# Half of the attention output projection moved into the attention rounds of a two-layer transformer step

## The chip, the cores and the metric

The kernel runs on one core of one Trainium2 chip. The metric is the device time of one execution in microseconds (us), the median of three runs. The engines named here are TensorE (PE in the rows; PEld is its weight load), VectorE (DVE), ScalarE (ACT), GpSimd (POOL) and the DMA queue of SyncE (SP). Each runs its own list of instructions strictly in order and waits on semaphores for the others.

## The reference

Two trunk layers are run over 576 tokens (512 of a prompt and 8 x 8 new tokens of eight sequences with a past). Cut to the part that matters here, one layer is:

```
y_conv = conv_module(glu_in)                  # 256 channels
o_att  = attention(q, kv, gates)              # 512 channels, 8 heads of 64: block scores, selected, window
y_pool = pool_mixer(u_pool)                   # 256 channels
mix = concatenate([y_conv, o_att, y_pool], -1) @ w_out + b_out      # 1024 x 1024
h = layer_norm(ALPHA * h + mix, ln1_g, ln1_b)
h = layer_norm(ALPHA * h + ffn(h), ln2_g, ln2_b)
```

Layer 0 has a dense gated FFN, layer 1 a mixture of eight experts. The line with `w_out` is the output projection that the change is about: half of its input channels (convolution and pool) do not come out of the attention.

## The kernel before, in words

Activations lie channel by token: 1024 channels are 8 tiles of 128 partitions, each 576 tokens wide; `h` is the residual, `yt` holds the concatenated input of the output projection (tiles 0 and 1 convolution, 2 to 5 attention, 6 and 7 pool). Some products are made in three parts for accuracy: an operand is split into a high part (a ScalarE copy to the type fp32r) and a low part (VectorE subtracts the high part from the whole), and TensorE adds high x high, high x low and low x high.

**The order of a layer**, written out by hand for each engine: input projections, convolution and pool, block compression (products `cmp0`, `cmp1`), the products `pm` and `pw` that fill `yt` tiles 6, 7, 0 and 1, then the attention, the output projection, the norm and the FFN.

**The attention** is a pipeline of 24 units (`units`): for each of four query tiles two halves of the heads, each with two branches w = 0 and 1 (prompt units), and between them sample units for the eight sequences. In round u, TensorE first waits until the weighted probabilities of unit u-3 are ready (`p_ready`), transposes them (`turn`, lines 1574 to 1582), computes scores of unit u between these (`scores`, lines 1539 to 1561) and multiplies with the values (`add_values`, lines 1594 to 1607). VectorE in its round u adds the biases to the scores of unit u and takes their maxima (`block_max`, `head_max`, lines 1072 to 1104), makes the softmax factors of unit u-2 (`sums`, lines 1117 to 1137), weighs its probabilities (`weigh`, lines 1145 and 1151: the last one signals `p_ready`), and in odd rounds copies a finished output (`out`, lines 1160 and 1165). ScalarE does the exponentials of unit u-1 (lines 762 to 772) and copies the transposes of unit u-3 out of PSUM (line 738). So VectorE's round u needs the scores that TensorE writes in its round u, and TensorE's round u+1 needs the weights that VectorE makes in its round u.

**PSUM** has eight banks. During the attention, scores go round a ring of four (0 to 3, `score_bank` and `score`), transposes use two (4, 5) and outputs two (6, 7). The two head scores of a step take two banks of the ring at once, and TensorE waits until both are free.

**The output projection** comes after the last round. ScalarE and VectorE split the eight tiles of `yt` (lines 796 and 1197); then product `o{m}` for each of eight output tiles is 8 x 3 x 2 = 48 matmuls of 128 x 288 (line 1644), 384 in a layer. VectorE adds each to `h` (line 1200) and sums for the norm (line 928). `h` was scaled and given the bias by ScalarE in rounds 4 to 11 (line 789). The weights are eight pieces of 128 x 1024, one for each product, held in four slots: the first four are loaded by SP after `cmp1` (line 427), split by ScalarE in rounds 16 to 19 (line 727) and by VectorE in rounds 17 to 20 (line 1111); the others follow as slots come free.

## Time and profile before

| | us |
|---|---|
| median of three runs | 1971.54 (1970.88 to 1973.59) |
| the profiled execution, its own time | 1975.1 |
| its span in the trace | 1973.6 |
| TensorE busy | 1788.7 (91%) |
| VectorE busy | 1280.1 (65%) |
| ScalarE busy | 910.1 (46%) |

Times in the trace are counted from the start of the span. In layer 0 the attention rounds begin at 204 us on VectorE and the output projection begins at 373.7; in layer 1 it is 1063 and 1227.4. A busy TensorE is one that has an instruction in flight, which is not the same as one at its peak. PEclk is the clock granted to TensorE as a share of full speed; it has two levels, half and full, so a mean between them tells how long each held.

### The profile page before, as it was taken

Reading aid. Unit: us, or ns where it says so; the run is one execution under the profiler, and the core shown is the slowest. Engines: PE = TensorE matmul, PEld = TensorE weight load, DVE = VectorE, ACT = ScalarE, POOL = GpSimd, SP = SyncE. Lnnn points to the kernel's source line nnn. Section 1 sums busy time; section 2 is a strip of 40 time slices with the busy share of each in tenths; the row PEclk is TensorE's granted clock in tenths of the full one; section 3 lists DMA queues with packets and bytes.
Section 4 is the critical chain, followed back from the end, with each engine's and each line's share of the span. In section 5 each row is a group of like instructions: output and inputs, shape, how many; then the busy total and the mean of one; then the engine's idle time right before and its main releaser. Section 6 shows DMA issues by size and latency. Waiting matters only on the chain.

```text
span 1973.6 us, 27038 instructions
## 1 busy us (share of the span) xinstructions
PE 1788.7 (91%) x9941; PEld 1474.1 (75%) x9941; DVE 1280.1 (65%) x2119; ACT 910.1 (46%) x1205; POOL 51.1 (3%) x74
## 2 busy tenths in 40 slices
PE   5999778889999999998998888969999999999990
PEld 3777445779999999986775455947888888888880
DVE  4593567545454454453954676367888888888885
ACT  3021566324212212212104665047888888888872
POOL 0000000000000000000000000011000000000002
PEclk9999887799999999998998896989999999999995
DMA  6340111111222222233311011058999999999995
GB/s 248 110 129 1 64 43 33 33 64 44 86 86 86 86 85 84 68 127 109 110 37 65 22 33 61 9 224 323 379 377 374 373 381 377 380 380 379 379 377 207
DMA packets 70270, 337.10 MB, mean 171 GB/s; under 512 B 15778, under 2 KB 28770, under 8 KB 51042
## 3 DMA queue, kind: packets, MB, share of 16 engines
q1 hardware_dynamic: 61506, 308.42, 41.9%
q0 software_dynamic: 6800, 23.38, 3.4%
q10 hardware_dynamic: 1872, 4.06, 0.5%
q8 instruction: 59, 0.97, 0.2%
q14 instruction: 33, 0.27, 0.0%
HBM read 317.04 MB, written 22.85 MB: 172 GB/s over the span
## 4 chain that ended last, share of the span: by engine, by line
PE 83%; DVE 9%; ACT 3%; DMA 2%; issue 2%; SPq 0%; ACTq 0%; POOL 0%; DVEq 0%
PE ps L1644 26%; PE ps L1748 18%; PE ps L1430 15%; PE ps L1769 9%; PE ps L1576 2%; PE ps L1442 2%; PE ps L1474 2%; PE ps L1596 2%; PE ps L1546 1%; DMA w<-in_moe_gu 1%; DVE parena L937 1%; PE ps L1558 1%; ACT parena L738 1%; DVE parena L1145 1%; PE ps L1754 1%
## 5 line engine op out<-in xcount | busy, mean ns | idle before, releaser
L1430 PE MATMUL ps<-h,w 128*128 128x288 f32 x1024 | 254.4, 412 | 15.7 <-ACT h L645 15.7
L1430 PEld LDWEIGHTS ps<-h,w 128*128 128x128 f32 x1024 | 197.3, 193 | 72.0 <-issue 17.0
L727 ACT ACTIVATE w_high<-w 128x1024 fp32r<-128x1024 f32 x82 | 87.0, 1061 | 265.9 <-PE ps L1644 264.7
L1748 PE MATMUL ps<-mixed_high,hidden_low 128*128 128x512 f32 x576 | 190.3, 402 | 2.5 <-DVE hidden_low L1336 2.5
L1748 PE MATMUL ps<-h_high,hidden_low 128*128 128x512 f32 (+1 forms) x576 | 161.5, 359 | 0.6 <-DVE w_middle L1331 0.5
L1644 PE MATMUL ps<-h_high,w_low 128*128 128x288 f32 x672 | 143.9, 296 | 0.0
L1644 PE MATMUL ps<-h_low,w_high 128*128 128x288 f32 x672 | 143.9, 296 | 0.0
L1644 PE MATMUL ps<-h_high,w_high 128*128 128x288 f32 x672 | 143.9, 296 | 0.0
L840 ACT ACTIVATE mixed_high<-w 128x2048 fp32r<-128x2048 f32 x74 | 139.1, 1912 | 7.4 <-DMA w<-in_moe_gu 4.5
L1217 DVE TENSOR_TENSOR parena<-parena,ps 128x576 f32<-128x576 f32 x22 | 16.6, 755 | 186.2 <-PE ps L1644 182.3
L1644 PE MATMUL ps<-hidden_low,w_high 128*128 128x288 f32 x608 | 131.4, 297 | 0.0
L1748 PEld LDWEIGHTS ps<-mixed_high,hidden_low 128*128 128x128 f32 x576 | 109.7, 190 | 28.8 <-issue 2.6
L840 ACT ACTIVATE h_high<-w 128x2048 fp32r<-128x2048 f32 (+1 forms) x72 | 113.5, 1624 | 37.6 <-DMA w<-in_moe_gu 36.1
L974 DVE SCALAR_TENSOR_TENSOR x<-uext,par,x 128x512 f32<-128x512 f32 x240 | 124.4, 518 | 8.6
L738 ACT ACTIVATE parena<-ps 128x512 f32<-128x512 f32 (+4 forms) x136 | 69.8, 513 | 116.6 <-PE ps L1576 39.8
L1748 PEld LDWEIGHTS ps<-h_high,hidden_low 128*128 128x128 f32 x576 | 102.6, 188 | 20.2 <-DVE w_middle L1331 2.3
L1353 DVE TENSOR_TENSOR hidden_high<-carena,down_high 128x2048 fp32r<-128x2048 f32 x48 | 110.0, 2291 | 1.6 <-ACT down_high L862 0.3
L1644 PEld LDWEIGHTS ps<-h_low,w_high 128*128 128x128 f32 x672 | 108.4, 189 | 0.0
L1644 PEld LDWEIGHTS ps<-h_high,w_low 128*128 128x128 f32 x672 | 108.4, 189 | 0.0
L1644 PEld LDWEIGHTS ps<-h_high,w_high 128*128 128x128 f32 x672 | 108.3, 189 | 0.0
L1111 DVE TENSOR_TENSOR w_low<-w,w_high 128x1024 fp32r<-128x1024 f32 x82 | 100.5, 1225 | 6.7 <-ACT w_high L727 4.3
L1644 PEld LDWEIGHTS ps<-hidden_low,w_high 128*128 128x128 f32 x608 | 98.1, 191 | 0.0
(334 smaller groups left out, 3558.0 us busy)
## 6 DMA issues: line engine op xcount, KB each, us to landing
w<-in_moe_gu SPq DMA_DIRECT2D x63, 2048.0 KB, 9.1
carena<-in_moe_dn SPq DMA_DIRECT2D x50, 1024.0 KB, 8.3
w<-in_split_w SPq DMA_DIRECT2D x82, 512.0 KB, 3.6
w<-in_w_in SPq DMA_DIRECT2D x8, 2048.0 KB, 10.8
bias<-in_moe_dn SPq DMA_DIRECT2D x13, 1024.0 KB
w<-in_moe_gu_last SPq DMA_DIRECT2D x12, 1024.0 KB, 8.7
parena<-sorted_rows POOLq DMA_DIRECT2D x12, 512.0 KB, 8.2
bias<-in_moe_dn SPq DMA_DIRECT2D x12, 512.0 KB, 11.4
```

Of the source, the lines that this page charges most:

```text
L727: done(nc.scalar.activation(piece_parts[p % 4][0], piece_raw[p % 4], ACT.Copy), w_high)
L738: ins = nc.scalar.activation(dst, src, ACT.Copy)
L840: nc.scalar.activation(up_high[c % 2][:, half], WR[k_ % 3][:, half], ACT.Copy).then_inc(up_high_ready, 1)
L974: ins = V.scalar_tensor_tensor(out=out_, in0=src(k), scalar=par("cw", l, c * CW + k), in1=out_, op0=ALU.mult, op1=ALU.add)
L1111: done(V.tensor_tensor(lo, piece_raw[p % 4], hi.bitcast(F32), ALU.subtract), w_low)
L1353: V.tensor_tensor(low, raw, high.bitcast(F32), ALU.subtract).then_inc(dn_low_ready, 1)
L1430: last = M(PS[0:rows, b + n, 0:HALF], w, act_[:, cols], start=(i == 0), stop=(i == len(steps) - 1))
L1442: last = M(PS[:, b + n, 0:HALF], mean[:, :], sq_[:, k % 2, cols], start=(k == 0), stop=(k == K - 1))
L1474: last = M(PS[0:HD, b, 0:2 * (NBLK + 1)], w[:, c, i, :], cmpt[:, c, :, :, i].rearrange("p b g -> p (b g)"), start=(i == 0), stop=(i == LB ...
L1644: last = M(PS[:, b + n, 0:HALF], w, act_[:, cols], start=(i == j == 0), stop=(i == len(steps) - 1 and j == 2))
L1748: last = M(PS[:, 2 + c % 2, 0:n], x_[:, k, :], w[:, k, :], start=(k == j == 0), stop=(k == KD - 1 and j == 2))
L1769: last = M(PS[:, 6 + n, :], h_, w[:, at:at + 512], start=(c == k == j == 0), stop=(c == NEC - 1 and k == last_k and j == 2))
```

## The change

The weight of the output projection is laid out by two halves of its input: four early pieces hold the rows for convolution and pool (`EARLY` = tiles 0, 1, 6, 7), each for two output tiles, and four late pieces those for attention (`LATE` = tiles 2 to 5).

- *Before round 0*, ScalarE splits the four early pieces and copies the four early tiles of `yt` to high parts; VectorE makes the low parts of the pieces. The low parts of the tiles follow on VectorE at the end of rounds 0 and 1. They lie in idle memory, partly in the slots from which the early pieces were loaded, so SP loads the late pieces only when all chunks are done.
- *In rounds 3 to 18*, TensorE begins its round with one chunk (`early_product`): 12 matmuls of 128 x 288 into PSUM bank 3, half of the columns of one output tile. VectorE ends its round by `h = ALPHA * h + chunk`. Chunk c waits until the sum of chunk c-1 has been made (`early_out`), as there is one bank.
- *The score ring* has banks 0 to 2.
- *In rounds 21 to 25* the late pieces are split (ScalarE 21 to 24, VectorE 22 to 25).
- *After the rounds*, only four tiles of `yt` are split, and each product has 24 matmuls. The bias is added with the product on VectorE. ScalarE's scaling of `h` is gone.

```diff
+                for i in range(4):
+                    split_high(l, pieces_of["early", i, l])
+                for i, k in enumerate(EARLY):
+                    act.wait_ge(w_low, pieces_start[l] + 4)
+                    done(nc.scalar.activation(early_high[i], yt[:, k, :], ACT.Copy), early_high_ready)
...
-                    if 4 <= u < 4 + KD:
-                        m = u - 4
-                        done(nc.scalar.activation(h[:, m, :], h[:, m, :], ACT.Identity, bias=par("bo", l, m), scale=ALPHA), h_scaled)
-                    elif 16 <= u < 20:
-                        split_high(l, pieces_start[l] + u - 16)
+                    if 21 <= u < 25:
+                        split_high(l, pieces_of["late", u - 21, l])
...
                 dve.wait_ge(out_state, 16 * 8 * (l + 1))
+                for i in range(4):
+                    split_low(l, pieces_of["early", i, l])
                 for u in range(U_L + 4):
...
-                    if 16 < u <= 20:
-                        split_low(l, pieces_start[l] + u - 17)
+                    if u < 2:
+                        for i in (2 * u, 2 * u + 1):
+                            dve.wait_ge(early_high_ready, 4 * l + i + 1)
+                            done(V.tensor_tensor(early_low[i], yt[:, EARLY[i], :], early_high[i].bitcast(F32), ALU.subtract), early_low_ready)
+                    if 3 <= u < 3 + 2 * KD:
+                        m, n = (u - 3) // 2, (u - 3) % 2
+                        cols = slice(n * HALF, (n + 1) * HALF)
+                        dve.wait_ge(early_full, 2 * KD * l + u - 2)
+                        done(V.scalar_tensor_tensor(out=h[:, m, cols], in0=h[:, m, cols], scalar=ALPHA, in1=PS[:, 3, 0:HALF],
+                                                    op0=ALU.mult, op1=ALU.add), early_out)
+                    if 21 < u <= 25:
+                        split_low(l, pieces_of["late", u - 22, l])
...
+                def early_product(c):
+                    m, n = c // 2, c % 2
+                    p = pieces_of["early", m // 2, l]
+                    cols = slice(n * HALF, (n + 1) * HALF)
+                    pe.wait_ge(w_low, p + 1)
+                    pe.wait_ge(early_low_ready, 4 * (l + 1))
+                    if c > 0:
+                        pe.wait_ge(early_out, 2 * KD * l + c)
+                    for i in range(4):
+                        w_hi, w_lo = piece(p, m % 2 * 4 * P + i * P)
+                        for j, (w, part) in enumerate(((w_hi, early_high[i]), (w_hi, early_low[i]), (w_lo, early_high[i]))):
+                            last = M(PS[:, 3, 0:HALF], w, part[:, cols], start=(i == j == 0), stop=(i == 3 and j == 2))
+                    last.then_inc(early_full, 1)
...
                 def score_bank():
                     e = entry[0]
-                    if e - l * S_L >= 4:
-                        pe.wait_ge(s_read, e - 3)
+                    if e - l * S_L >= 3:
+                        pe.wait_ge(s_read, e - 2)
                     entry[0] += 1
-                    return PS[:, e % 4, :]
+                    return PS[:, e % 3, :]
...
                     scored, to_score = 0, n_steps(u) if u < U_L else 0
+                    if 3 <= u < 3 + 2 * KD:
+                        early_product(u - 3)
                     if v >= 0:
                         pe.wait_ge(p_ready, l * U_L + v + 1)
```

The order of the instructions at three places follows, each from before and then from after. On TensorE, at the boundary of rounds 3 and 4 of layer 0, before (line 1596 ends round 3 with the values, line 1576 begins round 4 with transposes; in brackets the semaphores that an instruction waits for):

```order
L1596 MATMUL ps<-parena,vtok 64x256 [waits t_out]
L1596 MATMUL ps<-parena,vtok 64x256
L1576 MATMUL ps<-con,parena 128x128 [waits t_out,p_ready]
L1576 MATMUL ps<-con,parena 128x128 x3
L1539 MATMUL ps<-cblocks,qarena 128x16 [waits s_read]
```

and after (lines 1640, 1620 and 1583 are the same three; `h_low` and `w_middle` are the places that hold the parts of the early tiles):

```order
L1565 MATMUL ps<-h_low,w_high 128x288 [waits early_out,early_low_ready,w_low_ready]
L1565 MATMUL ps<-w_middle,w_high 128x288
L1565 MATMUL ps<-h_low,w_low 128x288
L1565 MATMUL ps<-h_low,w_high 128x288
L1565 MATMUL ps<-w_middle,w_high 128x288
L1565 MATMUL ps<-h_low,w_low 128x288
L1565 MATMUL ps<-h_low,w_high 128x288
L1565 MATMUL ps<-w_middle,w_high 128x288
L1565 MATMUL ps<-h_low,w_low 128x288
L1565 MATMUL ps<-w_middle,w_high 128x288 x2
L1565 MATMUL ps<-w_middle,w_low 128x288
L1620 MATMUL ps<-con,parena 128x128 [waits t_out,p_ready]
```

The chunk stands ahead of the wait for `p_ready`, and behind one for `early_out`, which VectorE gives at the end of its round before.

On VectorE, at the boundary of rounds 4 and 5 of layer 0, before (line 1095 ends the maxima of round 4, line 1117 begins the factors of round 5):

```order
L1091 ISA parena,sm<-bias,ps 128x512 [waits s_full,s_read]
L1091 ISA sm 128x1
L1095 TENSOR_SCALAR sm<-sm 128x4 [waits s_read]
L1117 TENSOR_SCALAR sm<-sm 128x1 [waits p_exp,t_full,p_max]
L1118 RECIPROCAL sm<-sm 128x1 [waits dve_own]
```

and after, with the sum of a chunk (line 1214) as the last of the round:

```order
L1105 ISA parena,sm<-bias,ps 128x512 [waits s_full,s_read]
L1105 ISA sm 128x1
L1109 TENSOR_SCALAR sm<-sm 128x4 [waits s_read]
L1214 SCALAR_TENSOR_TENSOR h<-h,ps 128x288 [waits early_full,p_max]
L1131 TENSOR_SCALAR sm<-sm 128x1 [waits p_exp,t_full,early_out]
```

It stands behind everything else of the round, so TensorE's next chunk follows VectorE's whole round.

On ScalarE, at the start of the attention of layer 0, before (line 717 ends `pw`, line 762 is the first exponential):

```order
L717 ACTIVATE yt<-ps,par 128x576 [waits z_full,z_free_act] x2
L762 ACT_TABLE_LOAD [waits p_max]
L762 ACTIVATE pc<-pc 128x32 [waits z_free_act]
L763 ACTIVATE parena,sm<-parena,sm 128x512 [waits act_own] x4
L763 ACTIVATE parena,sm<-parena,sm 128x512 [waits p_max,p_exp]
```

and after:

```order
L726 ACTIVATE yt<-ps,par 128x576 [waits z_full,z_free_act] x2
L738 ACTIVATE w_high<-w 128x1024 [waits piece_in0,z_full,z_free_act]
L738 ACTIVATE w_high<-w 128x1024 [waits piece_in1,z_full,w_high_ready]
L738 ACTIVATE w_high<-w 128x1024 [waits piece_in2,z_full,w_high_ready]
L738 ACTIVATE w_high<-w 128x1024 [waits piece_in3,z_full,w_high_ready]
L745 ACTIVATE h_low<-yt 128x576 [waits w_low_ready,w_high_ready]
L745 ACTIVATE h_low<-yt 128x576 [waits w_low_ready,early_high_ready] x2
L745 ACTIVATE w_middle<-yt 128x576 [waits w_low_ready,early_high_ready]
L779 ACT_TABLE_LOAD [waits p_max]
```

The four splits of pieces stand behind the last copy of `pw`, and VectorE's four low parts, which follow them one by one, stand ahead of its round 0.

## Rows read from the trace of the kernel before

**Rows 1.** The page: engines' busy times, then the chain that ended last, by engine.

```profile
PE 1788.7 (91%) x9941; PEld 1474.1 (75%) x9941; DVE 1280.1 (65%) x2119; ACT 910.1 (46%) x1205; POOL 51.1 (3%) x74
PE 83%; DVE 9%; ACT 3%; DMA 2%; issue 2%; SPq 0%; ACTq 0%; POOL 0%; DVEq 0%
```

**Rows 2.** Stretches, line 1644 alone, layer 0's projection: us, PE, PEld, clock, DMA.

```profile
373.00:427.00 54.00, 53.08 (x384) 52.88 (x384) 0.95 0.21 69
```

**Rows 3.** Timeline of TensorE in layer 1's projection: start, us, instruction (two each).

```profile
1228.00 0.68 PE L1644 MATMUL ps<-hidden_low,w_high 128*128 128x288 f32 x2
1228.48 0.68 PE L1644 MATMUL ps<-mixed_high,w_low 128*128 128x288 f32 x2
...
1232.03 0.43 PE L1644 MATMUL ps<-hidden_low,w_high 128*128 128x288 f32 x2
...
1243.93 0.43 PE L1644 MATMUL ps<-hidden_low,w_high 128*128 128x288 f32 x2
```

**Rows 4.** Stretches of rounds 4 to 18, both layers: PE, PEld, DVE, ACT, POOL, clock.

```profile
230.00:331.00 101.00, 85.77 (x499) 50.10 (x495) 68.84 (x287) 65.89 (x157) 0.00 (x0) 0.86 0.09 27
1086.00:1185.00 99.00, 82.52 (x499) 48.21 (x499) 68.79 (x287) 65.92 (x158) 0.00 (x0) 0.91 0.09 28
```

**Rows 5.** Timeline, layer 0: VectorE's round 5 ends, TensorE's rounds 6 and 7 begin.

```profile
240.12 0.39 DVE L1151 TENSOR_SCALAR x<-x,sm 128x320 f32<-128x320 f32 x1
...
241.70 0.33 PE L1580 MATMUL ps<-con,x 128*128 128x128 f32 x1
...
242.94 0.42 DVE L1160 COPY yt<-ps 128x256 f32<-128x256 f32 x1
...
243.73 0.92 PE L1546 MATMUL ps<-kvz,qarena 64*128 64x384 f32 x4 [0.28 <-DVE pc L1072]
...
250.11 0.48 DVE L1145 TENSOR_SCALAR parena<-parena,sm 128x512 f32<-128x512 f32 x1
...
250.65 1.02 PE L1574 MATMUL ps<-con,pc 128*8 128x128 f32 x4 [4.55 <-DVE parena L1145]
...
251.60 1.65 PE L1546 MATMUL ps<-kvz,qarena 64*128 64x384 f32 x4
...
253.38 0.56 DVE L1091 CUSTOM_DVE_ANT_0 x<-bias,ps 128x384 f32<-128x384 f32 x1 [2.18 <-PE ps L1546]
```

**Rows 6.** Timeline, layer 0: TensorE's round 4 begins, round 18, round 19.

```profile
230.25 0.66 PE L1576 MATMUL ps<-con,parena 128*128 128x128 f32 x4
...
323.75 0.47 PE L1580 MATMUL ps<-con,x 128*128 128x128 f32 x1
...
324.32 1.22 DVE L1111 TENSOR_TENSOR w_low<-w,w_high 128x1024 fp32r<-128x1024 f32 x1
...
331.23 1.02 PE L1574 MATMUL ps<-con,pc 128*8 128x128 f32 x4 [1.90 <-DVE parena L1145]
```

**Rows 7.** Timeline, layer 0: the start of the attention.

```profile
196.42 1.78 SPq L427 DMA_DIRECT2D w<-in_split_w  x4
...
203.16 0.74 ACT L717 ACTIVATE yt<-ps,par 128x576 f32<-128x576 f32 x1 [1.20 <-PE ps L1430]
...
204.71 0.19 DVE L1072 TENSOR_TENSOR pc<-ps,con 128x32 f32<-128x32 f32 x1 [5.01 <-PE ps L1539]
...
213.97 0.18 DVE L1130 TENSOR_REDUCE sm<-pc 128x4 f32<-128x32 f32 x1 [1.54 <-ACT parena L763]
```

**Rows 8.** Groups by line and shape, whole span: count, busy us, mean ns, idle before.

```profile
L727 ACT ACTIVATE w_high<-w 128x1024 fp32r<-128x1024 f32 x82 | 87.0, 1061 | 265.9 <-PE ps L1644 264.7
L1111 DVE TENSOR_TENSOR w_low<-w,w_high 128x1024 fp32r<-128x1024 f32 x82 | 100.5, 1225 | 6.7 <-ACT w_high L727 4.3
L1197 DVE TENSOR_TENSOR hidden_low<-yt,mixed_high 128x576 fp32r<-128x576 f32 x16 | 12.1, 758 | 2.3 <-ACT mixed_high L796 1.8
L1228 DVE SCALAR_TENSOR_TENSOR x<-h,ps 128x576 f32<-128x576 f32 x8 | 6.0, 754 | 2.8 <-PE ps L1644 2.7
L959 DVE SCALAR_TENSOR_TENSOR uext<-ps,par,x 128x288 f32<-128x288 f32 x4 | 2.1, 518 | 55.0 <-PE ps L1430 55.0
```

More of the change, by code:

```diff
@@ L196, in program @@
         mixed_parts = tiles(MHI), tiles(GLO)
+        early_high = [HLO[:, 2048 + TOK * i:2048 + TOK * (i + 1)] for i in range(3)] + [WMID[:, 0:TOK]]
+        early_low = [WMID[:, TOK * (i + 1):TOK * (i + 2)] for i in range(4)]
         hid_parts = tuple(t[:, 0:4 * TOK].rearrange("p (s k n) -> p s k n", s=2, k=2) for t in (GHI, GLO))
@@ L301, in program @@
             ev(n) for n in ("s_full", "s_read", "p_max", "p_exp", "p_ready", "t_full", "t_out", "av_done", "o_out"))
-        h_scaled, gate_spread = ev("h_scaled"), ev("gate_spread")
+        gate_spread = ev("gate_spread")
+        early_high_ready, early_low_ready, early_full, early_out = (
+            ev(n) for n in ("early_high_ready", "early_low_ready", "early_full", "early_out"))
         slot_ready, task_ready, route_masks = (ev(n) for n in ("slot_ready", "task_ready", "route_masks"))
@@ L332, in program @@
         for l in range(DEPTH):
-            for m in range(KD):
-                pieces_of["o", m, l] = len(piece_read)
-                piece_read.append(f"o{m}.{l}")
+            for i in range(4):
+                pieces_of["early", i, l] = len(piece_read)
+                piece_read.append(None)
+            for i in range(4):
+                pieces_of["late", i, l] = len(piece_read)
+                piece_read.append(f"o{2 * i + 1}.{l}")
             for c in range(NFC + 1 if l == 0 else 0):
@@ L721, in split_high @@
                         wait_z(f"cmp1.{l}")
+                    elif p < pieces_start[l] + 8:
+                        act.wait_ge(early_full, 2 * KD * (l + 1))
                     elif p < pieces_end[l]:
@@ L785, in _ @@
                             exp(u - 1, j)
-                    if 4 <= u < 4 + KD:
-                        m = u - 4
-                        done(nc.scalar.activation(h[:, m, :], h[:, m, :], ACT.Identity, bias=par("bo", l, m), scale=ALPHA), h_scaled)
-                    elif 16 <= u < 20:
-                        split_high(l, pieces_start[l] + u - 16)
+                    if 21 <= u < 25:
+                        split_high(l, pieces_of["late", u - 21, l])
                 act.wait_ge(o_out, O_L * (l + 1))
-                for k in MIXED:
+                for k in LATE:
                     done(nc.scalar.activation(mixed_parts[0][:, k, :], yt[:, k, :], ACT.Copy), mixed_high)
-                for m in range(KD):
-                    split_high(l, pieces_of["o", m, l] + 4)
+                for i in range(4):
+                    split_high(l, pieces_of["late", i, l] + 4)
                 if l == 1:
@@ L1174, in _ @@
                 dve.wait_ge(out_state, 16 * 8 * (l + 1))
+                for i in range(4):
+                    split_low(l, pieces_of["early", i, l])
                 for u in range(U_L + 4):
@@ L1199, in _ @@
                     wait_z(f"o{m}.{l}")
-                    free_z(V.tensor_tensor(flat(h[:, m, :]), flat(h[:, m, :]), pair(f"o{m}.{l}"), ALU.add))
+                    free_z(V.scalar_tensor_tensor(out=flat(h[:, m, :]), in0=pair(f"o{m}.{l}"), scalar=par("bo", l, m), in1=flat(h[:, m, :]),
+                                                  op0=ALU.add, op1=ALU.add))
                     add_up(h, m)
-                    split_low(l, pieces_of["o", m, l] + 4)
+                    if m % 2 == 1:
+                        split_low(l, pieces_of["late", m // 2, l] + 4)
                 norm(f"lm1.{l}", f"lv1.{l}", h, lambda k: par("g1", l, k))
@@ L1645, in split_product @@
                     full(last)
-                def piece(p, at):
-                    return tuple(w[:, at:at + P] for w in piece_parts[p % 4])
                 for m in range(KD):
-                    p = pieces_of["o", m, l]
+                    p = pieces_of["late", m // 2, l]
                     pe.wait_ge(w_low, p + 1)
-                    split_product(f"o{m}.{l}", [(piece(p, k * P), [part[:, k, :] for part in mixed_parts]) for k in MIXED],
-                                  split=(mixed_low, KD * l) if m == 0 else None)
+                    split_product(f"o{m}.{l}", [(piece(p, m % 2 * 4 * P + i * P), [part[:, k, :] for part in mixed_parts]) for i, k in enumerate(LATE)],
+                                  split=(mixed_low, 4 * l) if m == 0 else None)
                 norm(f"lm1.{l}", f"lv1.{l}")
@@ L1856, in layout @@
     mixed = np.concatenate([np.arange(256), att, np.arange(768, D)])
-    outs = [rows(w[mixed]).reshape(P, KD, KD, P).transpose(2, 0, 1, 3).reshape(KD, P, D) for w in v["w_out"]]
+    outs = [np.concatenate([rows(w[mixed]).reshape(P, KD, 4, 2, P)[:, part].transpose(2, 0, 3, 1, 4).reshape(4, P, D)
+                            for part in ((0, 1, 6, 7), (2, 3, 4, 5))]) for w in v["w_out"]]
     gu, dn = v["ffn_w_gu"][0], v["ffn_w_dn"][0]
```

15 lines of the change are left out of this document (10 added, 5 removed).

## The prediction

> **What bounds the kernel now.** I read the page first: TensorE is busy 91% of the span and makes 83% of the chain that ended last [rows 1]. So time is saved where TensorE has work taken off it, or where it waits. Then the two stages that the change touches. In the output projection TensorE is saturated: the 384 matmuls of layer 0 have it busy 53.08 of 54 us [rows 2]. At the full clock two matmuls start every 0.2644 us (45 such steps between the rows at 1232.03 and 1243.93), which is 132 ns for one; at half clock two take 0.48 us, 240 ns each [rows 3]. In the attention rounds 4 to 18 TensorE has something in flight for 85.8 of 101 us in layer 0 and 82.5 of 99 in layer 1, so 15.2 and 16.5 us look idle [rows 4]. The timeline shows what this idle time is. VectorE ends its round 6 with the last weighing at 250.11, done at 250.59; TensorE has waited 4.55 us for that and begins round 7 at 250.65; VectorE then waits 2.18 us for round 7's first scores, which begin at 251.60, and starts on them at 253.38 [rows 5]. The two engines hand the work to and fro; while one works, the other often has nothing left. In such a loop whatever stands between the end of VectorE's round and TensorE's first scores lengthens the round, idle time or not.
>
> **The change, part by part, for one layer.**
>
> *Saved in the projection: 25.4 us.* 192 of 384 matmuls leave, at 132 ns each. The projection begins at half clock before and after, so the full-clock pace is the one that goes. VectorE is no new bound there: for each product it has two operations of some 0.755 us (the sum of a product and the sum for the norm) and half a piece's low part, 0.61 [rows 8], 2.2 us with gaps, against 24 x 0.132 = 3.2 on TensorE. The split of four tiles fewer lies beside matmuls. The floor of this saving is therefore near 25; its ceiling is 26.5, half of 53.08 [rows 2].
>
> *Added at the start: 5.4 us.* Before, VectorE began round 0 at 204.71, having waited for the first scores [rows 7]. Now it makes four low parts first. ScalarE copies the first high part when its last `pw` copy is done, at 203.90 [rows 7], in 1.06 us; then VectorE needs 4 x (1.225 + 0.03) = 5.0 [rows 8], and ScalarE's 1.06 each stays ahead of it. 203.90 + 1.1 + 5.0 = 210.1, against 204.71. SP issues the pieces at 196.42 [rows 7], 7.5 us ahead of the first copy, so I take them as landed; if not, add up to 2 us.
>
> *Low parts of the four tiles: 1.7 us.* Two at the end of round 0 and two at the end of round 1, 4 x 0.79 = 3.2 us of VectorE [rows 8]. VectorE waited 1.54 us for the exponentials at 213.97 [rows 7], which takes the first 1.5. Bounds 0 and 3.2. ScalarE's copies of the tiles to high parts fall before the first exponential is due.
>
> *Three score banks: 0.5 us.* A pair of scores now waits until all but one of the scores before it have been read, not all but two. In rounds 0 and 1, where VectorE has no weighing between maxima, a pair may come up to 0.4 us late, four times: 0 to 1.6. Later VectorE weighs between two maxima, and what is behind the waiting pair on TensorE, transposes and values of an older unit, has slack. The existing wait of this kind is 0.28 us [rows 5].
>
> *Chunks: 23.9 us.* Chunk 0 runs while TensorE waits for the first weights. The other 15 stand at the head of rounds 4 to 18, ahead of the transposes and the scores for which VectorE waits: 15 x 12 x 0.1322 us. Idle time of TensorE does not take them, because chunk c waits for the sum of chunk c-1, and this is the last thing that VectorE does in its round: when the chunk may start, TensorE's wait for weights is over as well. Bounds: 0.1322 to 0.240 us for a matmul [rows 3].
>
> *Sums of chunks: 7.8 us.* One sum is 0.52 us by the nearest form, 128 x 288 with a PSUM operand, or 0.38 by half of 754 ns for twice the width [rows 8]; with its semaphore I take 0.56. It lies between the weights and the next chunk in 14 hand-overs, where chunk 0's sum is hidden. Where TensorE is the later of the two, the sum is free, so the bounds are 0 and 7.8.
>
> *Head starts lost: 3 us.* In some rounds the weights were ready long before VectorE's round ended, and TensorE began early. After the sample unit's weighing at 240.12, TensorE starts round 6 at 241.70, while VectorE ends its round 5 only at 243.36 [rows 5]: a lead of 1.66. In round 18 it is 1.79 (323.75 against 325.54 [rows 6]). Rounds 6, 11, 12, 14, 16, 17 and 18 of layer 0 have such leads, 0.14 to 1.79 us, 7.8 in all. A chunk that waits for the whole round ends them. Two splits of pieces, 2.5 us with gaps, leave rounds 17 and 18, and in rounds 6, 17 and 18 VectorE itself was late to the first scores. Bounds 0 and 7.8; I take 3.
>
> *Taken at nothing:* the splits of late pieces in rounds 21 to 25 (the same work as in 16 to 20 before, on the same engines); the bias, which rides on a sum made anyway; ScalarE's eight scalings of `h`, removed from an engine that is off the chain. The late pieces load when chunk 15 is done, three rounds before ScalarE wants them; behind them on SP stand only the FFN's or the experts' loads.
>
> Sum for a layer: -25.4 + 5.4 + 1.7 + 0.5 + 23.9 + 7.8 + 3.0 = **+16.9 us**. The attention grows by 42 and the projection shrinks by 25. Check on rounds 4 to 18: they take 101.0 us in layer 0 (230.25 to 331.23 [rows 6]) and would take 136. Two layers: +34. Against the profiled execution, 1975.1 us, that is 2009; against the median of the runs, which is 3.6 lower, **2005.5**.
>
> A rule of the skill speaks against this change. The trace shows VectorE and TensorE passing the turn at 250.59 to 250.65 [rows 5], and the change puts a product and its evacuation, both in one bank, into that turn. The Trainium skill, "Perfetto Trace Analysis", section "Matmuls", says that independent matmul groups should rotate through PSUM banks, so that the evacuation of one overlaps the matmuls of the next. With two banks for the chunks, the two terms of 7.8 and 3.0 would mostly go, and the layer would stand at some +6 by that rule. No run of before has chunks, so its trace can't show this yet.
>
> **The rivals.**
>
> *The chunks fill TensorE's waits (faster).* If the idle 15.2 and 16.5 us [rows 4] took chunks first, only 8.7 and 7.4 us of them would add, the sums and head starts nothing. With 7.6 at the start, the layers come to -9.1 and -10.4: 1952 us. For it: TensorE does idle 15%. Against: the order, which holds every chunk back to the end of VectorE's round. It decides if chunks begin while TensorE still lacks its weights. 4%.
>
> *Half of the hand-over is hidden.* Sums fall where TensorE is the late engine, and leads were worth nothing: -10.8 a layer, 1984. 8%.
>
> *The clock stays up.* Rounds 4 to 18 have a mean clock of 0.86 and 0.91 [rows 4], so half clock held 28% and 18% of them, 28 and 18 us, and full clock would save at most half of that, 23 us for both: 1982. The drop at round 7 follows 4.55 us without work [rows 5], and the change leaves such gaps where they are, since TensorE still waits out VectorE's round. The Trainium skill, "TensorE: Matmul & The Clock Gate", section "What's actually happening", has activity release a throttle that is the default, by which more dense matmuls in every round would keep it off. 9%, mostly for half of it, 1994.
>
> *Chunks at half clock (slower still).* More idle hand-overs may lower the clock further. If every chunk ran at 0.240 us for a matmul, 30 chunks would cost 1.3 us more each [rows 3]: 2044; a third of them, 2018. 9%.
>
> **How the numbers follow.** My own case has 70%, at 1992 to 2018 by its bounds (the sums 3 lower, the head starts 3 either way, the low parts and the ring 1.5 either way, for each layer). 1984 to 2024 leaves out the first rival, the low ends of the next two and the high end of the last, and holds some 8 in 10. About 0.2%, 4 us, is what a measurement of this kernel can tell from no change. Faster than 1967.6 needs the first rival: 0.04. Within 4 us: the clock rival at its full and the hidden hand-over together, 0.04. Slower: 0.92.
>
> **What would show it.** In the profile after, the projection stage has 192 matmuls in some 27.5 us; if it is over 30, the saving is wrong. VectorE's round 0 starts 5 to 6 us later after the `pw` copy. At the head of rounds 4 to 18 a chunk begins within 0.1 us of the end of VectorE's sum, and VectorE then waits some 2.5 us for scores in nearly every round; rounds 4 to 18 take 130 to 142 us. If chunks begin well before the weights, the first rival holds. If the clock of these rounds is above 0.95 or below 0.8, one of the clock rivals. The forecast is wrong if the rounds grow by less than 25 us.

## The result, and the profile after

The changed kernel takes 2029.39 us (2028.43 to 2032.24) against 1972.57 us of before beside it on the same chip: ratio 1.0289, interval 1.0272 to 1.0307. The forecast was slower, by 34 us; it is 57 us, beyond the end of its range. The profiled execution of after has a span of 2026.9 us, 53.3 longer than that of before.

The page of after, engines and chain, answers to [rows 1]:

```profile
PE 1811.8 (89%) x9941; PEld 1493.5 (74%) x9941; DVE 1295.4 (64%) x2151; ACT 897.7 (44%) x1189; POOL 50.3 (2%) x74
PE 80%; DVE 10%; DMA 4%; ACT 2%; issue 2%; POOL 1%; SPq 0%; DVEq 0%; ACTq 0%; POOLq 0%
```

TensorE has the same 9941 matmuls and is busy 23 us longer; the other 30 us of the span are waits.

The projection in stretches, line 1691 (1644 before) alone, layer 0 and layer 1 (us, PE, PEld, clock, DMA), answers to [rows 2]:

```profile
420.00:452.00 32.00, 27.10 (x192) 26.90 (x192) 0.93 0.14 50
1301.50:1329.50 28.00, 27.12 (x192) 26.92 (x192) 0.94 0.11 42
```

Rounds 4 to 18 in stretches, layer 0 and layer 1 (PE, PEld, DVE, ACT, POOL, clock), answer to [rows 4]:

```profile
238.00:376.70 138.70, 111.81 (x677) 79.03 (x675) 74.76 (x302) 56.50 (x146) 0.00 (x0) 0.89 0.10 31
1119.00:1256.40 137.40, 111.58 (x677) 78.81 (x675) 74.47 (x301) 56.51 (x146) 0.00 (x0) 0.90 0.09 32
```

Both stretches are cut where TensorE begins rounds 4 and 19, as before. They last 139 and 137 us where 101 and 99 were. TensorE now idles 26.9 and 25.8 us in them, not 15.2 and 16.5: 180 matmuls were added to these rounds, and the idle time, far from taking them, grew by 9 to 12 us.

The hand-over in the timeline, VectorE's round 5 ending and TensorE's round 6 beginning (layer 0), answers to [rows 5]:

```profile
255.20 0.45 DVE L1214 SCALAR_TENSOR_TENSOR h<-h,ps 128x288 f32<-128x288 f32 x1
...
255.80 0.37 PE L1565 MATMUL ps<-h_low,w_high 128*128 128x288 f32 x1 [1.20 <-DVE h L1214]
...
257.34 0.30 PE L1565 MATMUL ps<-w_middle,w_low 128*128 128x288 f32 x1
...
257.48 0.27 PE L1624 MATMUL ps<-con,x 128*128 128x128 f32 x1
...
257.80 0.52 PE L1583 MATMUL ps<-cblocks,qarena 128*128 128x16 f32 x4
...
258.46 0.19 DVE L1086 TENSOR_TENSOR pc<-ps,con 128x32 f32<-128x32 f32 x1 [2.80 <-PE ps L1583]
```

VectorE's sum ends at 255.65, the chunk begins 0.15 us later, takes 1.7 us, and only then come the transposes and the block scores; VectorE stands still for 2.80 us. This is the loop that the prediction described. What it did not see is in the view of waits: TensorE's idle time by line and releaser over the whole span (us, times, longest). Of before first:

```profile
PE ps L1574 <- DVE parena L1145: 29.0, 8, 7.0
PE ps L1574 <- DVE x L1145: 12.8, 6, 3.2
...
PE ps L1546 <- DVE sm L1091: 2.8, 6, 0.9
```

and of after (1590 is 1546 of before, 1105 is 1091, 1618 is 1574):

```profile
PE ps L1590 <- DVE sm L1105: 44.8, 24, 6.3
PE ps L1565 <- DVE h L1214: 27.2, 24, 2.2
PE ps L1618 <- DVE parena L1159: 4.8, 2, 2.5
```

Before, TensorE waited for weights (line 1574, the transposes). Now it waits 27.2 us for sums of chunks, which was forecast, and 44.8 us at its score matmuls, for a maximum that VectorE has yet to read out of the ring: 24 times where before had 6. Of the 44.8, the longest wait, 6.3 us and in each layer once, is VectorE at its early splits; the rest is the ring's: this line is gone where the ring has four banks again, as e5_four_score_banks below shows.

### The profile page after: what moved, and what is told of

Read it like the earlier page. It is cut to its first block, busy times and chain, and to the rows that moved or that the text cites. A ratio compares the mean times of both kernels' runs of the same rounds, so it can differ in the third digit from the quotient of the medians.

```text
span 2026.9 us, 27132 instructions
## 1 busy us (share of the span) xinstructions
PE 1811.8 (89%) x9941; PEld 1493.5 (74%) x9941; DVE 1295.4 (64%) x2151; ACT 897.7 (44%) x1189; POOL 50.3 (2%) x74
## 4 chain that ended last, share of the span: by engine, by line
PE 80%; DVE 10%; DMA 4%; ACT 2%; issue 2%; POOL 1%; SPq 0%; DVEq 0%; ACTq 0%; POOLq 0%
PE ps L1691 22%; PE ps L1792 16%; PE ps L1457 15%; PE ps L1813 8%; PE ps L1565 3%; PE ps L1469 2%; PE ps L1590 2%; DMA w<-in_moe_gu 2%; PE ps L1620 2%; PE ps L1501 2%; PE ps L1640 1%; DVE parena L1105 1%; DVE parena L1159 1%; PE ps L1602 1%; PE ps L1649 1%
## 5 line engine op out<-in xcount | busy, mean ns | idle before, releaser
L854 ACT ACTIVATE h_high<-w 128x2048 fp32r<-128x2048 f32 (+1 forms) x72 | 113.4, 1624 | 36.1 <-DMA w<-in_moe_gu 34.7
L1590 PE MATMUL ps<-kvz,qarena 64*128 64x512 f32 (+3 forms) x256 | 64.5, 586 | 44.8 <-DVE sm L1105 44.8
L1691 PE MATMUL ps<-hidden_low,w_high 128*128 128x288 f32 x480 | 103.7, 297 | 0.0
```

What stands on the lines that cost most here:

```text
L854: nc.scalar.activation(up_high[c % 2][:, half], WR[k_ % 3][:, half], ACT.Copy).then_inc(up_high_ready, 1)
L1590: M(ps[:, 0:(i + 1) * P], qp[rows, j, cols], kvz[rows, 2 - 2 * w, 0:(i + 1) * P], start=True, stop=True).then_inc(s_full, 1)
L1691: last = M(PS[:, b + n, 0:HALF], w, act_[:, cols], start=(i == j == 0), stop=(i == len(steps) - 1 and j == 2))
```

## The experiments

Theory after the result: the chunks in the serial turn cost what was forecast, and the ring of three banks, forecast at 1 us, costs most of what is missing; the late splits and the norm are small. Rivals: the chunks cost TensorE's time wherever they stand; ring and hand-over are the same waits; the late splits or a smaller saving make the difference. Every ratio is to the kernel before, on the same chip.

**The ring alone** (e1_three_banks). The kernel before, with three banks:

```diff
-                    return PS[:, e % 4, :]
+                    return PS[:, e % 3, :]
-                    if e - l * S_L >= 4:
-                        pe.wait_ge(s_read, e - 3)
+                    if e - l * S_L >= 3:
+                        pe.wait_ge(s_read, e - 2)
```

> The kernel before with one edit: the ring of score banks has three banks, not four; nothing else of the change. Forecast's term: 0.5 us a layer, at most 1.6, so +1 us (0 to +3). Rival, from the waits of 1.6 us that rounds 0 and 1 of the changed kernel show at their first maxima on scores: at least 3 us a layer there and more in the rounds where a pair of scores waits for the pair before it, so +6 to +14 us.

Measured: 1991.27 us, 1.0104 (1.0089 to 1.0118), so +20.5 us (17.6 to 23.3). The ring's term was out by a factor of twenty, and the rival's +6 to +14 was too low as well. Timeline of layer 0's rounds 0 and 1, first before:

```profile
207.36 1.13 PE L1546 MATMUL ps<-kvz,qarena 64*128 64x512 f32 x4 [0.86 <-DVE sm L1091]
...
208.71 0.17 DVE L1095 TENSOR_SCALAR sm<-sm 128x4 f32<-128x4 f32 x1
...
208.91 0.69 DVE L1091 CUSTOM_DVE_ANT_0 parena<-bias,ps 128x512 f32<-128x512 f32 x1
```

then with three banks:

```profile
208.92 1.13 PE L1546 MATMUL ps<-kvz,qarena 64*128 64x512 f32 x4 [0.95 <-DVE sm L1091]
...
210.16 0.69 DVE L1091 CUSTOM_DVE_ANT_0 parena<-bias,ps 128x512 f32<-128x512 f32 x1 [0.45 <-PE ps L1546]
...
211.00 1.67 PE L1546 MATMUL ps<-kvz,qarena 64*128 64x512 f32 x4 [0.95 <-DVE sm L1091]
...
212.74 0.69 DVE L1091 CUSTOM_DVE_ANT_0 parena<-bias,ps 128x512 f32<-128x512 f32 x1 [1.16 <-PE ps L1546]
```

Scores come in pairs, one bank each. With four banks a pair may start when the pair two back has been read, so it runs beside the maxima of the pair between. With three it starts only when a single score is left to be read, 0.69 us of VectorE's work, and takes 1.13 us itself (granted clock 1.00): VectorE waits the difference, 0.45 us, and where TensorE is slower, more (1.67 us for the pair at a clock of 0.64, 1.16 of waiting). And this is no matter of the first rounds alone. The view of waits of this kernel:

```profile
PE ps L1546 <- DVE sm L1091: 35.1, 25, 3.1
PE ps L1574 <- DVE parena L1145: 9.5, 5, 3.4
```

The wait has moved from the transposes to the scores, 35.1 us in 25 waits, spread over the rounds of both layers. What it costs hangs on the clock. The stretches of layer 1 (start, about rounds 4 to 18, the rest; columns as in [rows 4]), before:

```profile
1063.00:1088.00 25.00, 16.71 (x92) 10.27 (x92) 14.93 (x57) 12.59 (x28) 0.00 (x0) 0.86 0.15 43
1088.00:1187.00 99.00, 82.31 (x494) 47.64 (x492) 70.47 (x291) 65.90 (x158) 0.00 (x0) 0.90 0.09 28
1187.00:1226.00 39.00, 31.72 (x159) 20.25 (x157) 24.09 (x110) 19.08 (x58) 0.90 (x1) 0.68 0.12 41
```

and with three banks:

```profile
1067.00:1097.00 30.00, 23.71 (x90) 13.33 (x91) 14.74 (x56) 12.34 (x28) 0.00 (x0) 0.60 0.11 36
1097.00:1201.00 104.00, 88.83 (x490) 51.99 (x489) 70.21 (x289) 65.65 (x157) 0.00 (x0) 0.82 0.08 26
1201.00:1245.00 44.00, 36.30 (x164) 22.72 (x161) 24.47 (x112) 19.89 (x58) 0.95 (x1) 0.58 0.11 38
```

TensorE's granted clock is lower in all three, most at the start (0.86 to 0.60), where waits like those shown have come between its matmuls. Layer 0 differs. Its rounds 4 to 18 with three banks are

```profile
230.89:333.29 102.40, 85.63 (x497) 50.73 (x495) 69.69 (x288) 65.91 (x157) 0.00 (x0) 0.87 0.08 27
```

against 101.0 us at 0.86 in [rows 4]. Where the clock stayed, three banks cost 1.4 us; in layer 1's rounds 4 to 18, where it fell from 0.91 to 0.82, they cost 5.9 (98.6 to 104.5, cut where TensorE begins rounds 4 and 19). The whole attention grew by 4.9 us in layer 0 and by 14.7 in layer 1. The page of this kernel says the same of the whole span, of 1989.5 us:

```profile
PE 1809.5 (91%) x9941; PEld 1486.3 (75%) x9941; DVE 1279.9 (64%) x2119; ACT 910.3 (46%) x1205; POOL 51.5 (3%) x74
```

TensorE is busy 20.8 us longer than in [rows 1] with the same 9941 matmuls, and idle 4.9 us less (180.0 where it was 184.9). So three banks added no idle time to TensorE. They moved its waits to other places, and their price shows as slower matmuls, at a mean clock of 0.927 where before had 0.939.

**The hand-over** (e3_sum_after_block_max). The changed kernel, with VectorE's sum of a chunk moved (the block of lines 1210 to 1215, unchanged, stands right behind the block scores instead of at the round's end):

```diff
                     if u < U_L:
                         block_max(u)
                         ...
+                    if 3 <= u < 3 + 2 * KD:
+                        ...
                     if 2 <= u < U_L + 2:
                         sums(u - 2)
...
-                    if 3 <= u < 3 + 2 * KD:
-                        ...
```

> The changed kernel with one edit: VectorE's sum of a chunk stands behind the block scores of the round instead of at the round's end, so that the next chunk no longer waits for VectorE's whole round. Theory of the serial hand-over: chunks now begin while TensorE lacks its weights and fill its 15 to 16 us of waits in rounds 4 to 18; those rounds shrink by 15 to 25 us a layer against the changed kernel, total 1980 to 2000 us. Rival, that the chunks cost TensorE's own time wherever they stand (clock or order): rounds 4 to 18 stay at 135 to 140 us, total 2015 to 2030 us.

Measured: 1998.82 us, 1.0137 (1.0122 to 1.0151), 30 us below the changed kernel at 1.0289. Rounds 4 to 18 shrank by 14.0 and 12.7 us, a little less than the 15 expected at least. The line of waits for sums of chunks, 27.2 us in after, is gone; the ring's stays. Its view of waits, the first rows:

```profile
PE ps L1590 <- DVE sm L1105: 51.5, 28, 6.2
PE ps L1618 <- DVE parena L1159: 5.4, 2, 2.9
```

And the same thing as the Trainium skill's rule on rotating banks has it: two banks for chunks (e9_two_chunk_banks), the sums left at the rounds' ends. The second chunk bank is freed by letting two outputs of attention share one, which needs VectorE to copy an output at the head of its round and TensorE to wait for that copy:

```diff
-                    ps = PS[:, 6 + o % 2, :]
+                    ps = PS[:, 6, o % 2 * 256:o % 2 * 256 + 256]
...
-                    if c > 0:
-                        pe.wait_ge(early_out, 2 * KD * l + c)
+                    if c > 1:
+                        pe.wait_ge(early_out, 2 * KD * l + c - 1)
...
-                            last = M(PS[:, 3, 0:HALF], w, part[:, cols], ...
+                            last = M(PS[:, 3 + 4 * n, 0:HALF], w, part[:, cols], ...
```

> The changed kernel with two banks for the chunks, used in turn, so that a chunk waits for the sum two chunks back; the sums stay at the ends of VectorE's rounds, the score ring keeps three banks (the second chunk bank is freed by two outputs sharing one). By the rule that groups should rotate through banks this ends the serial hand-over as e3_sum_after_block_max does or better: 1990 to 2003 us. Rival, that the chunk's own 1.6 us ahead of the scores is the cost and not the wait for the sum: 2015 to 2029 us.

Measured: 1997.66 us, 1.0121 (1.0105 to 1.0138). The two ways end the same wait and give the same: 30 and 33 us. In the timeline of this kernel a chunk (253.28) begins before VectorE's sum of the chunk ahead of it (253.49):

```profile
253.28 0.40 PE L1565 MATMUL ps<-h_low,w_high 128*128 128x288 f32 x1
...
253.49 0.46 DVE L1214 SCALAR_TENSOR_TENSOR h<-h,ps 128x288 f32<-128x288 f32 x1
```

The Trainium skill's rule ("Perfetto Trace Analysis", section "Matmuls") holds here, with more than it promised in the prediction's sum: 22 us were worked out by it (two layers of 7.8 and 3.0), 33 came, since chunks that need not wait also go into TensorE's idle time: in rounds 4 to 18 it idles 13.1 us in each layer of this kernel, 26.9 and 25.8 in after.

**The fourth bank back** (e5_four_score_banks). The changed kernel with the shared output bank as above, the chunk in bank 7 and four score banks:

```diff
-                    return PS[:, e % 3, :]
+                    return PS[:, e % 4, :]
...
-                        ... in1=PS[:, 3, 0:HALF],
+                        ... in1=PS[:, 7, 0:HALF],
```

> The changed kernel with the fourth score bank given back: two outputs of attention share one bank (VectorE copies an output at the head of its round, TensorE waits for that copy before it begins the next output), and the chunk has the bank that this frees. If the ring's +19 us adds to the rest of the change, 2005 to 2013 us. Rival, that the chunks' hand-over hides the ring's cost or that the shared output bank costs as much: 2020 to 2032 us.

Measured: 2012.30 us, 1.0213 (1.0198 to 1.0228), 15 to 17 us below the changed kernel: a little less than the ring costs alone, so most of it adds. The five executions lie between 2004.50 and 2015.30 us, wider apart than those of after, so the 15 to 17 is good to some 5 us. The trace is of the fastest of them. In its view of waits the scores' wait for maxima is gone, and the first row is the wait for sums, 27.2 us in after:

```profile
PE ps L1565 <- DVE h L1214: 44.4, 24, 5.0
```

So in after the ring's waits had taken the place of some of the hand-over's. Rounds 4 to 18, layer 0 and 1, columns as in [rows 4]:

```profile
234.88:368.70 133.82, 106.95 (x678) 75.77 (x677) 74.19 (x301) 56.51 (x146) 0.00 (x0) 0.91 0.10 31
1105.17:1238.81 133.64, 106.00 (x678) 75.51 (x676) 74.17 (x301) 56.50 (x146) 0.00 (x0) 0.93 0.10 31
```

They are 32.8 and 35.0 us longer than before: the serial turn without the ring. Here too most of the ring's price shows as slower matmuls: TensorE is busy 1794.0 us in this kernel and 1811.8 in after, and idle 208.9 and 215.1.

Both together (e6_four_banks_sum_early), with the sum behind the round's first maximum, a little later than in e3_sum_after_block_max:

> The kernel of e5_four_score_banks with VectorE's sum of a chunk behind the first maximum of the round instead of at its end. If ring (19 us) and hand-over (30 us) are separate costs: 2029 - 49 = 1980 us (1972 to 1985). If they are the same waits counted twice: 1990 to 2000 us.

Measured: 1971.67 us, 0.9990 (0.9979 to 1.0000): 58 us below the changed kernel, even with before. So ring and hand-over are not the same waits counted twice. They do not simply add either, for removing both gives more than the 49 expected: the hand-over is worth 41 us (by the medians) to 44 us (by the ratios) once the ring is whole, and 30 with three banks; the ring is worth 27 to 29 once the hand-over is gone (from e3_sum_after_block_max, whose sum stands a little earlier), and 15 to 17 beside it. The stretches of rounds 4 to 18, layer 0 and 1, columns as in [rows 4]:

```profile
236.70:349.70 113.00, 101.07 (x677) 70.28 (x675) 74.59 (x301) 56.55 (x146) 0.00 (x0) 0.97 0.11 38
1093.20:1206.30 113.10, 103.55 (x677) 72.37 (x675) 74.61 (x302) 56.56 (x146) 0.00 (x0) 0.94 0.11 38
```

TensorE idles 11.9 and 9.6 us where before it idled 15.2 and 16.5, and its clock is 0.97 and 0.94, nearly all of the time at 2.4 GHz, where it was 0.86 and 0.91. The rounds grow by 12 and 14 us for 24 us of matmuls. This is the first rival of the prediction, and a part of the third, in an order that lets them happen. The Trainium skill's rule that activity releases the throttle ("TensorE: Matmul & The Clock Gate", section "What's actually happening") goes with these two numbers; in the changed kernel the chunks came between waits, and its 0.89 and 0.90 show little of it.

**Controls.** The shared output bank alone in the kernel before (e11_shared_output_bank), and a fifth score bank with it (e7_before_five_banks, `(0, 1, 2, 3, 7)[e % 5]` in place of `e % 4`):

> The kernel before with nothing but the shared bank for two outputs of attention (copy of an output at the head of VectorE's round, four score banks). A control for the runs that use it: if the sharing costs nothing, 1969 to 1976 us; if it costs what a fifth score bank gave back in e7_before_five_banks, 1977 to 1990 us.

> The kernel before with five score banks instead of four (outputs share a bank as in e5_four_score_banks, the fifth score bank is the one that this frees); projection as before. If the ring is what holds scores back with four banks too: 1955 to 1966 us. If four are enough: 1968 to 1976 us.

Measured: 1974.84 us, 1.0005 (0.9996 to 1.0015), and 1972.23 us, 1.0003 (0.9992 to 1.0014). Neither differs from before. Four banks are enough and three are too few: pairs of scores in two pairs of banks.

**The late splits** (e2_late_splits). In the kernel before, four splits moved by five rounds (ScalarE from 16 to 19 to 21 to 24, VectorE from 17 to 20 to 22 to 25):

```diff
-                    if 16 < u <= 20:
-                        split_low(l, pieces_start[l] + u - 17)
+                    if 21 < u <= 25:
+                        split_low(l, pieces_start[l] + u - 22)
```

> The kernel before with one edit: the four splits of pieces that stand in rounds 16 to 20 stand in rounds 21 to 25, as in the changed kernel (ScalarE 21 to 24, VectorE 22 to 25). Forecast's term: nothing, 0 us (-1 to +1). Rival: in the last rounds there is less that hides four low parts of 1.23 us, so +2 to +8 us for the two layers, in rounds 22 to 25.

Measured: 1973.41 us, 1.0009 (1.0001 to 1.0018), +1.8 us (0.2 to 3.5). Not nothing, but small: four low parts of 1.22 us in each layer would be 9.8 us if none were hidden.

**The saving by itself** (e4_half_projection). The kernel before with half of its projection left out; the edits are those of the changed kernel's projection (tiles `(2, 3, 4, 5)` alone), with attention untouched:

```diff
-        MIXED = (0, 1, 6, 7, 2, 3, 4, 5)
+        MIXED = (2, 3, 4, 5)
```

> The kernel before with half of its output projection left out (the products of the conv and pool tiles are not computed, nor their high and low parts, and four pieces a layer are loaded instead of eight); attention as before. Forecast's term: 192 matmuls of 132 ns a layer less, -50.8 us. Rival, from layer 1 of the changed kernel, where the norm and the experts behind the shorter projection took 4.6 us longer: -42 to -47 us.

Measured: 2118.53 us, 1.0747 (1.0731 to 1.0763), which says nothing on the saving: with half of the projection gone the router sends the tokens elsewhere, and the experts ran 2304 matmuls on line 1749 where before ran 1728. The trace up to layer 1's projection does not depend on that. The 192 matmuls of layer 1's projection alone, as in [rows 2]:

```profile
1202.50:1230.50 28.00, 27.54 (x192) 27.33 (x192) 0.92 0.11 42
```

The last of them ends at 1230.38, against 1280.32 in before: 49.9 us for two layers, where 50.8 were forecast. But the variance of layer 1's norm, the next dense work of TensorE, slowed down. The 32 matmuls of that line in stretches of before, of this kernel and of after (us, PE, PEld, clock, DMA):

```profile
1285.00:1293.60 8.60, 8.46 (x32) 5.50 (x32) 1.00 1.01 432
```

```profile
1235.00:1246.50 11.50, 11.20 (x32) 7.49 (x32) 0.74 1.01 431
```

```profile
1333.50:1345.00 11.50, 10.92 (x32) 7.34 (x32) 0.75 1.01 432
```

Behind 27 us of projection the clock of these matmuls is 0.74 and 0.75, behind 53 us it was 1.00; a chunk, a ring or a split has no part in it, since this kernel has none. The other kernels agree, in both layers: 8.45 or 8.46 us behind a whole projection, 9.9 to 11.3 us behind half of one. Whether the 2.5 to 2.7 us are lost in the end is another matter. The first product of the experts in layer 1, before and after:

```profile
1338.92 0.79 PE L1748 MATMUL ps<-mixed_high,hidden_low 128*128 128x512 f32 x1 [2.45 <-DVE hidden_low L1336]
```

```profile
1387.16 0.79 PE L1792 MATMUL ps<-mixed_high,hidden_low 128*128 128x512 f32 x1 [3.10 <-DVE hidden_low L1363]
```

It begins 58.6 us behind the end of the projection before (1280.32) and 58.1 us behind it after (1329.04): the router between them took that much less, so the norm's loss had been made up by then.

**The work moved into waits** (e8_work_moved_into_waits). The kernel of e6_four_banks_sum_early, with the early pieces' low parts out of the start and the chunks two rounds later (ScalarE's splits and copies move with them; the cut leaves them out):

```diff
-                for i in range(4):
-                    split_low(l, pieces_of["early", i, l])
                 for u in range(U_L + 4):
...
+                    for i in {1: (0,), 2: (1, 2), 3: (3,)}.get(u, ()):
+                        split_low(l, pieces_of["early", i, l])
+                    for i in {3: (0, 1, 2), 4: (3,)}.get(u, ()):
+                        dve.wait_ge(early_high_ready, 4 * l + i + 1)
+                        ...
+                    if u == 25:
+                        for i in range(4):
+                            split_low(l, pieces_of["late", i, l])
...
-                    if 3 <= u < 3 + 2 * KD:
-                        early_product(u - 3)
+                    if 5 <= u < 5 + 2 * KD:
+                        early_product(u - 5)
```

> The kernel of e6_four_banks_sum_early with the splits moved to where VectorE waits: early pieces and low parts at the ends of rounds 1 to 4 instead of ahead of round 0 and in rounds 0 and 1, chunks in rounds 5 to 20 instead of 3 to 18, late pieces' low parts at the end of round 25. If the start costs 5 to 8 us a layer as forecast and the waits of 1.5 to 5.8 us in rounds 2 to 4 take it: 10 to 18 us below e6_four_banks_sum_early, 1957 to 1970 us. Rival, that these waits are needed by something else: within 4 us of e6_four_banks_sum_early.

Measured: 1958.36 us, 0.9935 (0.9919 to 0.9951): faster than both kernels, 13 us below e6_four_banks_sum_early. The start of the attention in the timeline, after and then this kernel (before is in [rows 7]):

```profile
205.54 5.01 DVE L1125 TENSOR_TENSOR w_low<-w,w_high 128x1024 fp32r<-128x1024 f32 x4 [5.42 <-ACT w_high L738]
210.58 0.19 DVE L1086 TENSOR_TENSOR pc<-ps,con 128x32 f32<-128x32 f32 x1
```

```profile
205.00 0.19 DVE L1091 TENSOR_TENSOR pc<-ps,con 128x32 f32<-128x32 f32 x1 [5.00 <-PE ps L1588]
```

With the late splits put back to rounds 22 to 25 (e12_start_moved_only):

> The kernel of e8_work_moved_into_waits with the late pieces' low parts again one in each of rounds 22 to 25, as in the changed kernel; the early splits stay moved and the chunks stay in rounds 5 to 20. If the start is what e8 gained (13 us), 1957 to 1962 us; if the late splits are worth the 2 us of e2_late_splits here too, 1960 to 1963 us; if they made most of it, 1966 to 1972 us.

Measured: 1959.05 us, 0.9924 (0.9907 to 0.9940). The same. So it is the start that was worth the 13 us, together with the chunks two rounds later, which no run separates from it; and the late splits can stand in either place.

One more step (e10_chunk_behind_scores), the chunk behind the round's first scores instead of ahead of them, with its sum two maxima later; the cut shows TensorE's part:

```diff
-                    if 5 <= u < 5 + 2 * KD:
-                        early_product(u - 5)
...
                             scored = until
+                            if at == 0 and 5 <= u < 5 + 2 * KD:
+                                early_product(u - 5)
```

> The kernel of e8_work_moved_into_waits with one move: a chunk stands behind the round's first scores on TensorE instead of at the round's head, and its sum at VectorE's third maximum. If TensorE's wait for ScalarE's copy of the first transposed tile takes a part of the chunk and VectorE gets its first scores earlier: 4 to 20 us below e8, 1938 to 1954 us. Rival, that TensorE has no more room and the next round's scores come as much later: 1954 to 1965 us.

Measured: 1966.63 us, 0.9966 (0.9953 to 0.9979), 8 us worse than e8_work_moved_into_waits: the rival, a little beyond its end. In its view of waits the wait for weights has grown:

```profile
PE ps L1623 <- DVE parena L1164: 25.1, 8, 6.9
PE ps L1623 <- DVE x L1164: 14.2, 6, 2.9
```

That is 39.3 us, where the trace of e8_work_moved_into_waits has 27.1 on the same two lines; the 7.6 us of waits for sums that stand there are gone. Behind the first scores, the chunk no longer fills TensorE's wait for weights.

## Why the prediction was right or wrong, step by step

Where the 53.3 us between the two spans lie, read from the two traces (the start up to TensorE's round 4, then rounds 4 to 18, the rest of the attention, the projection, and what follows it; rounded):

| stretch | forecast a layer | layer 0 | layer 1 |
|---|---|---|---|
| start (230.25 to 238.07; in layer 1, from its first block scores, 23.8 to 33.8) | +7.6 | +7.8 | +10.0 |
| rounds 4 to 18 | +34.7 | +37.7 | +38.9 |
| last rounds | 0 | +2.1 | +3.4 |
| projection | -25.4 | -26.0 | -25.8 |
| behind it (in layer 0, up to the first block scores of layer 1) | 0 | +0.7 | +4.6 |

- *Projection, -25.4 a layer:* right. 53.08 us of matmuls became 27.10 and 27.12, and the half projection alone gave 49.9 for both layers.
- *Start, +5.4, and low parts, +1.7:* right in size. VectorE's round 0 begins at 210.58, not 204.71 (5.9). From the first block scores to round 4 it is 7.4 and 10.0 us more than before in after, and 4.4 and 5.3 with the ring whole in e5_four_score_banks, but 6.9 and 9.6 in e6_four_banks_sum_early, so the terms are known to a few us only. Moving the work into waits, with the chunks two rounds later, gave 13 us back, against 14 for the two terms.
- *Chunks, +23.9, sums, +7.8, leads, +3:* right. They come to 34.7 a layer. These rounds grew by 32.8 and 35.0 with four score banks (e5_four_score_banks) and by 37.7 and 38.9 with three, so the ring has 4 to 5 of that. Their cause, the serial turn, was shown by taking it away in two ways. Both gave 30 to 33 us, and 41 to 44 with a whole ring. The wait for the chunk ahead shows in 24 of the 30 rounds. How the three terms share the sum was not measured.
- *Three score banks, +0.5, at most 1.6:* wrong, and this is the step that failed. It measured 20.5 us for two layers alone, and 15 to 17 in the changed kernel. The prediction counted four pairs of 0.4 us in rounds 0 and 1 and then wrote that "later VectorE weighs between two maxima, and what is behind the waiting pair on TensorE [...] has slack". The existing wait of 0.28 us was taken as typical, but it was a wait with four banks. With three, TensorE's waits for maxima at the scores went from 6 to 25, over both layers' rounds. TensorE's idle time in all did not grow, so these waits replaced others; but the clock fell, and the same matmuls were busy 20.8 us longer. The term had priced a wait by its length alone. A bound from the nearest row has to be taken from a row with the same number of buffers, or from the whole loop: pairs in three banks have no second pair.
- *Late splits at nothing:* 1.8 us for two layers (0.2 to 3.5), a small miss.
- *The time behind the projection at nothing:* not settled. The norm ran 2.5 us slower, and that was made up before the experts. The 4.6 us of layer 1 came after that. They begin where ScalarE waited 4.25 us for a transfer on GpSimd's queue (to 1395.71): the next expert weight was split late, and TensorE waited 2.60 us for it (to 1402.91). From the end of layer 1's projection to the end of the span, before took 693.3 us and after 697.9. But the traces of the five kernels with a whole projection lie between 690.4 and 694.3, and those of the eight with half of it and the same experts' work between 692.1 and 697.9. So a cost of some 2 us is possible, and the rest of the 4.6 is no more than executions differ by.
- *The rivals:* none of the four. The hidden hand-over and the rising clock did not come, since the order forbade them, as the prediction said. Half-speed chunks did not come as a cause of their own: the clock of these rounds was 0.89 and 0.90.

Three of the prediction's sums are a little off: 203.90 + 1.1 + 5.0 is 210.0, 15 x 12 x 0.1322 is 23.8, and the bounds that it lists for its own case add up to some 1988 at the low end, not 1992. None of them bears on the result.

With the forecast's +34, less its 1 for the ring, plus 16 and 1.8, the sum is 51, where the spans are 53 and the medians 57 apart. The 2 to 6 us between are not accounted for; the price of the ring beside the chunks is known to some 5 us, and the time behind the projection differs by as much.

## What to carry to other kernels

Before a ring of buffers gives one up, count it in the unit that the producer fills at a time: here scores come in pairs, so three banks are one pair and a half, and the two engines overlap less. Work that is put into another engine's waits must not wait for the last thing that engine does in its round: moving one sum up, or one more buffer, gave back 30 to 44 us. And when an edit takes a buffer to make room, cost that alone, over every round in which the ring turns, and not by the length of the waits alone: here TensorE idled no longer, and its matmuls were slower.

## What the runs showed of the hardware

- TensorE's clock moved with waits that an edit adds or takes away. With three score banks and nothing else, layer 1's start ran at 0.60, most of it at 1.2 GHz, where it had 0.86, and the 9941 matmuls of the span were busy 20.8 us longer, while TensorE idled 4.9 us less. It need not move: in layer 0's rounds 4 to 18 the same edit left the clock at 0.87, where before had 0.86. With the chunks free to run and the ring whole, rounds 4 to 18 ran at 0.97 and 0.94, where before had 0.86 and 0.91. So in these runs work put into TensorE's idle time also gave back clock, and waits that were only moved cost it.
- The norm's matmuls, 4.8 us behind the end of the projection in all three kernels, had a clock of 1.00 where 53 us of projection stood ahead of them, and of 0.74 and 0.75, half of the stretch at 1.2 GHz, where 27 us did. In layer 1 the 2.5 us that this took had been made up at the experts' first product.
- Two outputs in one bank of PSUM, with the copy ordered against the next writes, cost nothing that can be measured (1.0005).
